# The tail of a mixture-of-experts decoder layer: the last two row tiles stored by another queue, residual rows added one tile ahead

**Trace summary.** One profiled execution on the slowest core, in us unless ns is written; L12 is line 12 of the kernel. 1 busy time (PEld: TensorE's weight loads), 2 busy tenths in 40 slices (PEclk: granted clock), 3 DMA queues, 4 the chain that ended last, 5 costly groups with the idle time before them and its releaser, 6 DMA issues.

```text
span 1119.2 us, 15233 instructions
## 1 busy us (share of the span) xinstructions
PE 1053.2 (94%) x4936; PEld 491.1 (44%) x4936; DVE 625.3 (56%) x1409; ACT 420.2 (38%) x956; POOL 121.0 (11%) x197
## 2 busy tenths in 40 slices
PE   4899989999999998978999999988899999999986
PEld 2564433344454544654555444443433333333332
DVE  2500799999899999857666343345133223222265
ACT  5421853640586532566777221221111111111123
POOL 0302000000000022330000000011011111111042
PEclk9999999999999998789999999998899999999999
DMA  9703516520500031645000121237659597568467
GB/s 339 254 9 97 226 41 261 211 96 0 113 1 1 1 101 56 180 132 121 1 1 24 38 74 64 76 134 313 273 201 413 213 360 260 204 229 301 180 226 284
DMA packets 72598, 170.89 MB, mean 153 GB/s; under 512 B 26591, under 2 KB 43095, under 8 KB 62153
## 3 DMA queue, kind: packets, MB, share of 16 engines
q1 hardware_dynamic: 57996, 122.84, 31.4%
q0 software_dynamic: 14528, 47.13, 11.9%
HBM read 237.25 MB, written 23.92 MB: 233 GB/s over the span
## 4 chain that ended last, share of the span: by engine, by line
PE 58%; DVE 6%; DMA 3%; issue 2%; ACT 1%; POOL 1%; SPq 0%; POOLq 0%; DVEq 0%; ACTq 0%
PE psum L1557 15%; PE psum L1446 10%; PE psum L1581 7%; PE psum L1073 5%; PE psum L1351 4%; DVE mem L2484 3%; PE psum L1053 2%; PE psum L1545 2%; PE psum L1396 2%; PE psum L1386 2%; DMA mem<-in_w_exp_up 1%; POOL mem L917 1%; PE psum L1568 1%; DMA mem<-y_of_slot,slot_i 1%; PE psum L1604 1%
## 5 line engine op out<-in xcount | busy, mean ns | idle before, releaser
L1557 PE MATMUL psum<-mem 128*64 128x512 f32 x768 | 172.5, 602 | 4.0 <-DMA mem<-in_w_exp_up 2.9
L1053 PE MATMUL psum<-mem 128*128 128x512 f32 (+1 forms) x384 | 147.8, 541 | 1.4 <-DVE mem L2139 0.8
L1073 PE MATMUL psum<-mem 128*128 128x512 f32 x320 | 140.7, 595 | 0.0
L1446 PE MATMUL psum<-mem 128*128 128x512 f32 x256 | 113.1, 595 | 0.6 <-issue 0.6
L2697 DVE TENSOR_TENSOR mem<-psum,mem 128x256 f32<-128x256 f32 x24 | 10.2, 424 | 164.7 <-ACT mem L2079 164.7
L1053 PEld LDWEIGHTS psum<-mem 128*128 128x128 f32 x384 | 71.6, 190 | 69.0 <-issue 58.8
L1557 PEld LDWEIGHTS psum<-mem 128*64 128x64 f32 x768 | 53.9, 138 | 104.5 <-issue 100.5
L1073 PEld LDWEIGHTS psum<-mem 128*128 128x128 f32 x320 | 59.9, 190 | 77.6 <-issue 76.3
L1581 PE MATMUL psum<-mem 128*64 128x512 f32 x384 | 87.6, 598 | 0.5 <-ACT mem L2088 0.5
L2235 DVE TENSOR_SCALAR_CACHE_REDUCE marks<-mem,top_try_low 128x384 uint16<-128x384 uint16 (+2 forms) x96 | 84.5, 941 | 0.6
L2235 DVE TENSOR_SCALAR_CACHE_REDUCE marks<-mem,top_try 128x384 bf16<-128x384 bf16 (+2 forms) x90 | 79.2, 942 | 0.5
(11 more groups left out here) (422 smaller groups left out, 1454.7 us busy)
## 6 DMA issues: line engine op xcount, KB each, us to landing
mem<-in_w_exp_gate SPq DMA_DIRECT2D x48, 1024.0 KB
mem<-in_w_exp_up SPq DMA_DIRECT2D x48, 1024.0 KB
mem<-in_w_exp_down SPq DMA_DIRECT2D x48, 1024.0 KB
mem<-in_w_ada SPq DMA_DIRECT2D x24, 1024.0 KB, 15.0
y_of_slot<-mem POOLq DMA_DIRECT2D x24, 512.0 KB, 5.6
mem<-in_x_prompt SPq DMA_DIRECT2D x16, 512.0 KB, 5.3
mem<-in_w_in SPq DMA_DIRECT2D x3, 2048.0 KB, 7.6
h_rows<-mem POOLq DMA_DIRECT2D x8, 512.0 KB, 2.9
```

Source lines behind the costliest of these rows:

```text
L1053: mm = pe.matmul(bank[0:rows(i), 0:width], h_t[:, k, cols(i)], w[:, k, 0:width], start=(k == 0), stop=(k == KT - 1))
L1073: mm = pe.matmul(bank[:, 0:n_t], w[:, k, c0:c0 + P], h_t[:, k, t0:t0 + n_t], start=(k == 0), stop=(k == KT - 1))
L1446: mm = pe.matmul(psum[0:r, 2 * (p % 2) + c, :], mix_t[:, k, cols(i)], w_out[:, k, c * 512:(c + 1) * 512], start=(k == 0), stop=(k == KT - 1))
L1557: mm = pe.matmul(psum[half_rows(half), 2 + u, :].rearrange("p (n f) -> p n f", n=2), x_slot_t[:, u, k, half_rows(half)], gate_up_w[2 * u + ...
```

**Old kernel.**

- median of 3 runs: 1120.41 us (1120.09 to 1121.06)
- profiled execution, its own time: 1120.99 us
- its span in the trace: 1119.2 us
- TensorE busy: 1053.2 us, 94% of the span
- VectorE, ScalarE, GpSimd busy: 56%, 38%, 11%
- granted TensorE clock, mean: 0.974
- last matmul of the last step (line 1581) ends: 1070.44 us

**Task.**

```python
def hmoe(h, w_rg, b_rg, w_re, b_re, w_eg, w_eu, w_ed):
    ...
    gates = jnp.sum(jax.nn.one_hot(eid, N_EXPERTS, dtype=jnp.float32) * weights[..., None], axis=-2)
    out = jnp.zeros_like(h)
    for e in range(N_EXPERTS):
        a = jax.nn.silu(h @ w_eg[e]) * (h @ w_eu[e])
        out = out + gates[..., e:e + 1].astype(h.dtype) * (a @ w_ed[e])
    return out

def layer_forward(x, c, ...):
    ...
    h2 = modulate(rms_norm(x, norm2_g), sh_m, sc_m)
    x = x + g_m * hmoe(h2, w_rg, b_rg, w_re, b_re, w_eg, w_eu, w_ed)
    return x, gla_state.astype(x.dtype), dk, dv, ik

def reference(...):
    ...
    y_prompt = rms_norm(xp, final_norm_g)
    y_sample = rms_norm(xs, final_norm_g)
```

**Modification.** SyncE issues the stores of the last two steps, and their arrival is signalled on two semaphores that had counted loads of `x`. GpSimd waits for the first of them, issues the four gathers of tiles 2 and 3, and waits for the second. TensorE adds the residual rows (and for tile 3 the last step's rows) of the next tile ahead of its wait for the current tile's gathers. The second gather of the last tile (7) signals on a semaphore of its own, so that the first one's rows can be added when they are there.

```diff
+            for j, stored in ((STEPS - 2, s_x[1]), (STEPS - 1, s_x[2])):
+                sp.wait_ge(s_y_rows, 2 * (j + 1))
+                sp.dma_start(y_of_slot[1 + j * P:1 + (j + 1) * P, :], y_rows[:, j % 2, :]).then_inc(stored, 16)
+
             for p, i in enumerate(TAIL_ORDER):
                 sp.wait_ge(s_y_ready, p + 1)
...
                     at_pair = slot_i[0:r, n * TILES + i:n * TILES + i + 1]
+                    if (i, n) == (TAIL_ORDER[-1], 1):
+                        pool.indirect_dma_start(y[i][0:r, :], None, y_of_slot[0:1 + held_from(i), :], bass.IndirectOffsetOnAxis(at_pair, axis=0)).then_inc(s_xs[0], 16)
+                        continue
...
             for i in TAIL_EARLY:
                 gather_rows(i)
-            store_rows(STEPS - 2)
             pool.wait_ge(s_gate_up, STEPS)
-            pool.wait_ge(s_ys[0], 16 * (STEPS // 2))
-            gather_rows(TAIL_MIDDLE[0])
-            store_rows(STEPS - 1)
-            gather_rows(TAIL_MIDDLE[1])
-            pool.wait_ge(s_ys[1], 16 * (STEPS // 2))
+            pool.wait_ge(s_x[1], 16 * (TILES // 3 + TILES // 2 + 1))
+            for i in TAIL_MIDDLE:
+                gather_rows(i)
+            pool.wait_ge(s_x[2], 16 * (TILES // 3 + 1))
             for i in TAIL_ORDER:
                 if i not in TAIL_EARLY + TAIL_MIDDLE:
                     gather_rows(i)
...
-            for i in TAIL_PE:
+            def start_tile(i):
                 freed_by = {4: 0, 6: 1, 7: 2}
                 if i in freed_by:
                     pe.wait_ge(s_y_sum, TAIL_DVE.index(freed_by[i]) + 1)
                 add_on_pe(i, x1[:, i, :], True, False)
                 if i in TAIL_MIDDLE:
                     add_last_rows(i, 1, False, False)
-                pe.wait_ge(s_yp[i], 32)
+
+            start_tile(TAIL_PE[0])
+            for i, following in zip(TAIL_PE, TAIL_PE[1:] + (None,)):
+                if following is not None:
+                    start_tile(following)
+                pe.wait_ge(s_yp[i], 32 if i != TAIL_ORDER[-1] else 16)
                 add_on_pe(i, y_a[i], False, False)
+                if i == TAIL_ORDER[-1]:
+                    pe.wait_ge(s_xs[0], 16 * (STEPS // 2 + 1))
                 add_on_pe(i, y_b[i], False, True).then_inc(s_y_sum_pe, 1)
```

**Effect.** Faster: a run takes 0.57% less time than it did.

The changed kernel took 1115.53 us (median of 6, 1112.30 to 1116.95) beside 1120.85 us for the kernel before (median of 6). The medians are 5.3 us apart. The ratio on record is 0.9943 with a 95% interval of 0.9925 to 0.9960: 6.4 us less, between 4.5 and 8.4. The profiled execution took 1114.18 us with a span of 1112.4 us. Not all of the 6.8 us between the two spans belongs to the change. A landmark ahead of everything that changed is the last matmul of the last step but one: its rows go into the first of the two moved stores, and it already ends earlier.

A forecast was written before the change was run, and what follows sets the result against it. The prediction took the end to hang on the rows GpSimd gathers back, held up by the last step's store. 1120.4 - 4.0 - 1.8 = 1114.6 us, plus 0.2 back for output stores: 1114.8, within 1112.6 to 1117.4.

The forecast's parts named there:

- 4.0 for the earlier gathers: Tail, GpSimd to TensorE: ten gathers that need the last store start 4.0 us earlier, all of it reaching TensorE.
- 1.8 for the residual rows: TensorE's last stretch: 4 of 20 matmuls, tile 7's residual rows, move into the wait for tile 6, saving 1.8 us.
- 0.2 back: End of the kernel: output stores that now fall closer together cost 0.2 us.
- the separate signal for the last gather: Tile 7's second gather: its split signal matters only if it lands after its first is added; given nothing.
- The ten gathers were to start 4.0 us earlier: GpSimd in the tail: middle gathers issued without a break to about 1082.4 us; the ten start there instead of 1086.37.
- The last store was allowed five us: Last step's store on SyncE: leaves at about 1076.6 us, allowed five us with gathers beside it, lands by 1082.
- I let all 4.0 us through to TensorE: Tail, DMA engines: they carry the earlier gathers in a hole, so the full 4.0 us reaches TensorE.
- The hole in the DMA rate: Slices from 1089 to 1092 us: DMA at 204 and 172 GB/s, 290 to 420 around; earlier gathers fill it.
- the first term: Tail: with the last store on SyncE, the ten gathers start 4.0 us earlier, all of it passed to TensorE.
- The slower outcome that was feared: Shared DMA engines: middle gathers land late, VectorE's sums and freed banks slip, time 1122.7 us; slower had chance 0.03.

**Why the time came out near the prediction, and which steps missed.**

The main cause, outright: GpSimd used to issue the last step's store between gathers that didn't need it, and then waited for it before the ten gathers that did. With the store out of the way those ten start 3.8 us earlier in the tail, which alone is worth 3.6 us (standard error 0.5, at equal clock, by a fit of 91 executions with a common slope on their mean granted clock; 4.3 by the plain ratio). With the residual rows of the next tile added ahead of the wait, worth 1.5 (0.5), and the separate signal for tile 7's second gather, 1.0 (0.8), it makes the whole: 0.57% or 6.4 us by the ratio, 5.8 us (0.5) at equal clock, which the three parts add up to within their errors.

The forecast was 1114.8 us, 5.6 less than before: 4.0 for the earlier gathers, 1.8 for the residual rows, and 0.2 back. Measured were 1115.53 us beside 1120.85 and, with the same kernel measured once more, 1115.15 beside 1122.22. That the sum came this close is in part luck: the earlier gathers were taken too large by some 0.7 us in the traces, and the separate signal for the last gather, put at nothing, about made up for it. Point by point:

- The ten gathers were to start 4.0 us earlier: 3.8 in the traces, counted from the end of the last matmul of the last step but one (12.13 us behind it against 15.93). That matmul is the landmark that the table of the profile before calls the last one of the last step; the last step's own matmuls end 4.5 us later. In the first trace of the changed kernel the 3.8 are three pieces: the four gathers of tiles 2 and 3 ahead of them (the middle gathers) start 0.7 us earlier, since the store that they wait for is issued 0.3 sooner and lands 0.45 sooner; GpSimd issues them in 5.67 us instead of 6.29, without the store among them; and 2.5 us of wait for the last store are gone. In the other traces with the stores on SyncE the middle gathers start between 0.3 us later and 0.1 earlier, and the issuing is shorter by 1.3 to 1.6 us instead; the sum is 3.8 in each. The last store was allowed five us, and took 2.6.
- "I let all 4.0 us through to TensorE" is the step that was mis-sized, as far as the traces tell. In four traces with the stores on SyncE tile 6's rows were in use 3.8, 2.0, 2.9 and 4.6 us earlier than in the trace of before, 3.3 on average (the second trace with the stores as before has them 0.6 us later than the first). The last gather of all took 10.9, 12.5, 11.9 and 9.5 us from its start to its landing there, against 10.1 and 10.4 in the two traces with the stores as before; in the first of the four only 3.0 of the 3.8 us were left for it. The times alone, 3.6 us (0.5) for the earlier gathers, don't tell a full 4.0 from 3.3. The hole in the DMA rate that was to take the earlier gathers up, two slices of 1.5 us at 204 and 172 GB/s, became three at 269 to 242. The ten start with more still under way: the last of the four middle gathers lands 5.2 us behind that start, against 3.4 before. From there to the last landing the rate is 361 GB/s against 343, for 22.4 us against 21.6. That this backlog makes the landings longer is the likely reason, and wasn't tested by itself. In the last five full slices the engines run at 411 to 424 GB/s, as they did before at 411 to 422. The Trainium skill, "DMA: Bandwidth & Descriptors", Specifications, gives 435 GB/s as the ceiling of the fabric; the slices of the changed kernel stay just under it.
- The residual rows were to give 1.8 us: the last stretch went from 8.87 to 7.15 us, 1.7 less. By the times the reorder alone is worth 1.5 us (0.5). In the one trace of it, which is of the slowest of ten executions, the granted clock was 0.62 behind a wait of 2.64 us, a part at 1.2 GHz; 16 matmuls took 8.83 us, and the term was gone there.
- The separate signal for tile 7's second gather was given nothing. That missed: with the gathers earlier and TensorE's part shorter, this gather lands when TensorE is about done with tile 6. With the whole change but one common signal TensorE waited 0.95 us between the two tiles. In the changed kernel's trace it landed at 1103.8 us, about 1.0 us after tile 6 was done, and TensorE used that time for the first gather's rows; in a second trace of the same kernel it was about 0.3 us. By the times, at equal mean clock, the signal's worth is 1.0 us with an error of 0.8, so only the traces show it.
- The 0.2 us put back for output stores that fall closer together weren't seen: from the end of the last matmul to the end of the span it is 6.05 us before and 6.06 after.
- The reason given for the first term, the store on SyncE, is not what most of it needs: moving the store ahead of the gathers on GpSimd starts the ten 2.5 us earlier, SyncE 1.3 more. With GpSimd still storing, but ahead of the four gathers, the kernel was 3.5 us faster (0.5) against 3.6 with the stores moved, and in the whole change 5.5 (0.7) against 5.8. The errors would hide a difference of about 1 us. The last store, issued ahead of the gathers, lands in 2.9 us from GpSimd, and in 2.6 from SyncE; behind two gathers of GpSimd's it took 6.3. The Trainium skill, "Trainium Kernel Development and Optimization", Key Constraints, says that the queues of SyncE, ScalarE and GpSimd share the same 16 DMA engines and that issuing from several saves only the sequencer's issue time; these runs agree as far as they go, with 1.3 us of earlier start for SyncE and no difference in time beyond the errors.

The slower outcome that was feared, gathers and stores in each other's way until VectorE's sums slip and the time is 1122.7 us, was priced without a sum, and shows up at most as the longer landing of the last gathers. What stays open is how much of a single execution's time is clock: 1.2 us of the 6.8 between the spans of before and of the changed kernel, and 2.2 of 4.2 us in the trace with the stores alone moved, arose ahead of anything that changed.

**What to carry to other kernels.**

When transfers of one engine depend on each other, issue the one that others wait for ahead of those that don't need it; the order of the issues was worth as much here as another queue, within errors of 0.7 us. After an earlier start, follow the last transfer's landing and not its issue: part of the gain can stay in longer landings, 0.5 of 3.8 us on average here, and the consumer's wait can move to the transfer behind the one that was watched. Where the stages before drift from one execution to the next, measure from a landmark right ahead of the change, and in more than one trace.

**What the runs showed of the hardware.**

- The same store of 512 KB from GpSimd's queue landed 2.9 us after its issue when no gather was issued just ahead of it (two traces), and 6.3 us behind two gathers of 512 KB (two traces).
- In the run with only the residual rows moved, TensorE waited 2.77 us, worked 5.42 us and waited 2.64 us, and its granted clock then was 0.62 over 4 us, 0.50 (1.2 GHz) in the last two of them. The kernel before waited 2.60, 1.64 and 2.02 us between its bursts in the same part and stayed at 1.00.
- The mean granted clock of an execution goes with its time. It lay between 0.969 and 0.981 over the executions of this study; the fit gives 0.62 us for each 0.001, so 7.4 us over that range, more than the whole change.
